# First two attention jobs scored, biased and exponentiated within the band's value projection

**Trace summary.** How to read it: one execution, slowest core, us unless ns; L and a number is a source line. 1 busy time by engine, 2 the same in 40 slices (tenths; PEclk the granted TensorE clock), 3 DMA queues, 4 the chain that set the end, 5 groups by cost and what they waited for, 6 DMA issues and landing times. The chain is left out here.

```text
span 714.5 us, 14008 instructions; the slowest of 8 cores (708.8 to 714.5 us)
## 1 busy us (share of the span) xinstructions
PE 660.3 (92%) x5853; PEld 611.9 (86%) x5853; DVE 373.0 (52%) x706; ACT 307.3 (43%) x504; POOL 25.1 (4%) x56
## 2 busy tenths in 40 slices
PE   3999999999999998997999887878899999999994
PEld 3999899899999998865787765778899999999994
DVE  3682440540304424418887565776867666646323
ACT  5561422321213310124986764765555444454320
POOL 1100000000000000004002000000000000000000
PEclk9999999999999999998999999999999999999998
DMA  8820532251313631597678745556256544636201
GB/s 254 263 87 34 164 75 89 70 151 55 105 45 103 222 104 39 137 278 219 200 212 181 207 136 178 205 182 222 74 172 209 179 176 170 224 140 243 82 1 63
DMA packets 48007, 106.28 MB, mean 149 GB/s; under 512 B 9552, under 2 KB 27616, under 8 KB 41520
## 3 DMA queue, kind: packets, MB, share of 16 engines
q1 hardware_dynamic: 47944, 105.38, 47.1%
HBM read 90.89 MB, written 14.48 MB: 147 GB/s over the span
## 5 line engine op out<-in xcount | busy, mean ns | idle before, releaser
L78 PE MATMUL frt_pp<-frt_xh,kept_split 128*128 128x264 f32 (+3 forms) x352 | 109.5, 311 | 12.2 <-DVE frt_xl L673 11.8
L80 PE MATMUL frt_pp<-frt_xh,kept_slab 128*128 128x264 f32 (+3 forms) x352 | 108.0, 307 | 0.0
L79 PE MATMUL frt_pp<-frt_xl,kept_split 128*128 128x264 f32 (+3 forms) x352 | 107.9, 306 | 0.0
L78 PE MATMUL frt_pp<-frt_wv_hi,frt_xh 128*128 128x260 f32 (+3 forms) x328 | 99.6, 304 | 1.9 <-DVE frt_wv_lo L679 1.9
L79 PE MATMUL frt_pp<-frt_wv_lo,frt_xh 128*128 128x260 f32 (+3 forms) x328 | 98.9, 302 | 0.0
L80 PE MATMUL frt_pp<-frt_wv_hi,frt_xl 128*128 128x260 f32 (+3 forms) x328 | 98.9, 301 | 0.0
L78 PEld LDWEIGHTS frt_pp<-frt_xh,kept_split 128*128 128x128 f32 x352 | 67.3, 191 | 15.1 <-issue 11.7
L2124 DVE TENSOR_TENSOR tail_wl<-kept_rows,tail_wh 128x2048 fp32r<-128x2048 f32 (+1 forms) x22 | 54.4, 2474 | 37.1 <-ACT tail_wh L2009 37.1
L665 DVE SCALAR_TENSOR_TENSOR kept_more<-frt_pp,frt_rrow 128x512 f32<-128x512 f32 (+3 forms) x32 | 19.1, 599 | 102.1 <-PE frt_pp L80 101.8
L79 PEld LDWEIGHTS frt_pp<-frt_xl,kept_split 128*128 128x128 f32 x352 | 67.6, 192 | 2.9
L80 PEld LDWEIGHTS frt_pp<-frt_xh,kept_slab 128*128 128x128 f32 x352 | 67.4, 192 | 3.0
(11 more groups left out here) (332 smaller groups left out, 1526.1 us busy)
## 6 DMA issues: line engine op xcount, KB each, us to landing
kept_rows<-in_w_gu SPq DMA_DIRECT2D x15, 1024.0 KB, 4.8
kept_raw<-in_w_slab SPq DMA_DIRECT2D x24, 512.0 KB, 5.0
kept_rows<-mid_neg_c SPq DMA_DIRECT2D x8, 1024.0 KB, 11.1
kept_rows<-in_x_ctx SPq DMA_DIRECT2D x7, 1024.0 KB, 10.6
kept_raw<-in_w_gu SPq DMA_DIRECT2D x7, 1024.0 KB, 4.8
kept_rows<-in_w_dn SPq DMA_DIRECT2D x5, 1408.0 KB, 6.0
kept_raw<-in_w_dn SPq DMA_DIRECT2D x3, 1408.0 KB, 5.8
out_va<-kept_more SPq DMA_DIRECT2D x16, 256.0 KB, 2.2
```

What stands on the lines that cost most here:

```text
L78: nc.tensor.matmul(out, a_hi(k), b_hi(k), start=(k == 0), stop=False, skip_group_check=True)
L79: nc.tensor.matmul(out, a_hi(k), b_lo(k), start=False, stop=False, skip_group_check=True)
L80: last = nc.tensor.matmul(out, a_lo(k), b_hi(k), start=False, stop=(k == kk - 1), skip_group_check=True)
```

**Old kernel.**

| | before |
|---|---|
| time, median of 3 runs | 717.3 us (717.07 to 717.43) |
| the profiled execution's time | 716.53 us |
| its span, slowest core | 714.5 us |
| spans of the 8 cores | 708.8 to 714.5 us |
| TensorE matmul busy | 660.3 us (92%) |
| VectorE busy | 373.0 us (52%) |
| ScalarE busy | 307.3 us (43%) |
| DMA moved | 106.28 MB |

**Task.**

```python
h = rmsnorm(x, norm_mix_pre); z = h @ w_in          # q_A k_A v_A forget_A q_B k_B v_B
logf = log_sigmoid(forget_A + b_forget)
c = cumsum(logf)
# group A, 8 heads of 64, query blocks of 128
s = q @ k.T * SCALE + (c[t] - c[s])                  # causal
p = softmax(s); o_A = p @ v
# group B: own chunk and 8 before, relative bias; then per-group rmsnorm,
mix = concat(norm(o_A), norm(o_B)) @ w_out
x = x + rmsnorm(mix); x = x + rmsnorm(SwiGLU(rmsnorm(x)))
```

**Patch.** Eight score groups (jobs 0 and 1, four groups each), with their biases and exponentials, are issued in `front` between the `vb` tiles: after `vb` tiles 2, 3, 4 and 5, two groups each. They write score banks that are the second halves of three projection banks and one spare bank; the biased scores go into the room where the first block's `x` halves lay, so VectorE begins after `vb` tile 1. The pieces are loaded ahead of `vb` and split on ScalarE after `vb` tiles 0 and 1; the bias is loaded from within `rows_out`. The value weights of `vb` are split after the `kb` tiles of half 0 rather than half 1 (the two halves alternate). `attend` leaves those scores, biases and exponentials out. In `tail`, rooms are shared with the earlier ones; one part of the first output weight is split later, output weight 2 is split ahead of the rescaled band halves, and the first two gate/up units use the high half of `h` before waiting for the low one.

```diff
@@ front
+        EARLY = {2: [(0, 0), (0, 1)], 3: [(0, 2), (0, 3)], 4: [(1, 0), (1, 1)], 5: [(1, 2), (1, 3)]}
...
+        S = [[pp[0][:, 1, :], pp[1][:, 1, :]], [pp[2][:, 1, :], plf[:]]]
...
-                    sp.dma_start(neg_c, ncp).then_inc(s_out, 16)
-                    sp.wait_ge(s_cs, 3)
-                    sp.dma_start(t["csum"], css).then_inc(s_out, 16)
-
-                def attention_in():
+                    sp.dma_start(neg_c, ncp).then_inc(l_neg, 16)
+                    sp.wait_ge(s_out, 16)
+                    sp.wait_ge(s_cs, 1)
+                    sp.wait_ge(l_neg, 16)
                     load_bias(sp, neg_c, kept, 0)
+                    sp.wait_ge(s_cs, 3)
+                    sp.dma_start(t["csum"], css).then_inc(s_out, 16)
...
+                def early_score(n, g):
+                    i = JOBS[n][2]
+                    k = S0[n] + g
+                    tiles = job_groups(n)[g]
+                    w = len(tiles) * P
+                    c0 = tiles[0] * P
+                    q = slice(i * P - OWN0, (i + 1) * P - OWN0)
+                    diag = tiles[-1] == i
+                    if k == 0:
+                        pe.wait_ge(s_lr, NR)
+                    pe.wait_ge(kept.piece_low, 2 + tiles[-1] // 4)
+                    if k >= 2:
+                        pe.wait_ge(kept.biased, 2 * (k - 1))
+                    keys = [kept.split[:, x * SEQ + c0:x * SEQ + c0 + w] for x in range(2)]
+                    for x, (a, b) in enumerate(((kept.q_high, keys[0]), (kept.q_high, keys[1]), (kept.q_low, keys[0]))):
+                        for e in range(2):
+                            r = slice(64 * e, 64 * e + 64)
+                            last = nc.tensor.matmul(S[e][k % 2][:, :w], a[r, q], b[r, :], start=(x == 0), stop=(x == 2 and not diag),
+                                                    skip_group_check=True)
...
+                    if kind == "vb" and i in EARLY:
+                        for n, g in EARLY[i]:
+                            early_score(n, g)
...
-                    if kind == "vb" and i >= 2:
-                        for x in range(2 * (i - 2), min(2 * (i - 2) + 2, PIECE0[1])):
+                    if kind == "vb" and i < 2:
+                        for x in range(3 * i, min(3 * i + 3, PIECE0[1])):
                             split_high(x)
+                    if kind == "vb" and i in (4, 5):
+                        early_exps(i - 4)
                     if (kind, b) == ("kb", 0):
                         lf_out(i)
-                    if (kind, b) == ("kb", 1):
                         w_high(20 + i)
...
-                    if (kind, b) == ("kb", 1):
+                    if (kind, b) == ("kb", 0):
                         w_low(20 + i)
...
+                dve.wait_ge(s_tile, TILE_AT["vb", 0, 1] + 1)
+                dve.wait_ge(kept.bias[0], 32)
+                for n in range(2):
+                    for g, tiles in enumerate(job_groups(n)):
+                        k = S0[n] + g
+                        w, c = len(tiles) * P, tiles[0] * P
+                        dve.wait_ge(kept.scored, k + 1)
+                        for e in range(2):
+                            low = kept.nm[n][:, e:e + 1]
...
+                            nc.vector.tensor_tensor_reduce(kept.sx[n][:, e, c:c + w], S[e][k % 2][:, :w],
+                                                           kept.rows[:, e * SEQ + c:e * SEQ + c + w], -1.0,
+                                                           3.0e38 if g == 0 else low, ALU.add, ALU.min, low).then_inc(kept.biased, 1)
@@ attend
                     if what == "score":
-                        score(n, g)
+                        if n > 1:
+                            score(n, g)
...
                 for x in pieces_of(1):
                     split_high(x)
-                for e in range(2):
-                    exps(0, e)
...
                     if what == "score":
-                        biased(n, g)
+                        if n > 1:
+                            biased(n, g)
...
-        FIRST_AT = {(NJOB - 2, 1): 0, (NJOB - 1, 0): 1, (NJOB - 1, 1): 2}
-        FIRST_LOW_AT = {(NJOB - 1, 0): 0, (NJOB - 1, 1): 1}
+        FIRST_AT = {(NJOB - 1, 0): 0, (NJOB - 1, 1): 1}
+        FIRST_LOW_AT = {(NJOB - 1, 1): 0}
@@ tail
-        SPLIT_AFTER = {0: 2, 2: 3, 3: 4, 5: 5}
+        SPLIT_AFTER = {0: 3, 3: 4, 5: 5}
...
+                units = [(slabs(GATE0 + j), pg[2 * (j % AHEAD) + a][:, 0:T], a) for j in range(2) for a in range(2)]
                 for k in range(KD):
+                    pe.wait_ge(s_hh, k + 1)
+                    for (_, h_w, l_wt), out, a in units:
+                        nc.tensor.matmul(out, h_w[:, a, k, :], hh[k], start=(k == 0), stop=False, skip_group_check=True)
+                        nc.tensor.matmul(out, l_wt[:, a, k, :], hh[k], start=False, stop=False, skip_group_check=True)
                     pe.wait_ge(s_hl, k + 1)
-                    for j in range(2):
-                        last = gate_up(j, k)
-                        if k == KD - 1:
+                    for x, ((_, h_w, _), out, a) in enumerate(units):
+                        last = nc.tensor.matmul(out, h_w[:, a, k, :], hl[k], start=False, stop=(k == KD - 1), skip_group_check=True)
+                        if k == KD - 1 and x % 2:
                             last.then_inc(s_pgu, 1)
...
                 w_high(1)
                 band_factor()
+                w_high(2)
                 rescaled_high()
...
                 w_low(1)
                 rescale()
+                w_low(2)
                 rescaled_low()
```

More of the change, by code:

```diff
@@ L140, in front @@
         wv_hi, wv_lo = (m.sb(f"wv_{x}", [P, KD, VF], F32R) for x in ("hi", "lo"))
-        xh = [m.sb(f"xh{u}", [P, KD, w], F32R) for u, w in enumerate(WIDTHS)]
-        xl = [m.sb(f"xl{u}", [P, KD, w], F32R) for u, w in enumerate(WIDTHS)]
+        xh, xl = ([kept.rooms[:, x * KD * BLK:(x + 1) * KD * BLK].rearrange("p (k t) -> p k t", k=KD), m.sb(name, [P, KD, WIDTHS[1]], F32R)]
+                  for x, name in enumerate(("xh1", "xl1")))
         scratch = kept.rows
@@ L145, in front @@
         wf = m.sb("wf", [P, KD, H])
+        S0 = counted(score_count(n) for n in range(NJOB))
+        E0 = counted(1 if is_stream(n) else 2 for n in range(NJOB))
+        EARLY = {2: [(0, 0), (0, 1)], 3: [(0, 2), (0, 3)], 4: [(1, 0), (1, 1)], 5: [(1, 2), (1, 3)]}
         so = [kept.more[:, u * WIDTHS[1]:(u + 1) * WIDTHS[1]] for u in range(NSO)]
@@ L181, in front @@
         st = kept.stored
+        l_neg = m.sem("bias_rows_stored")
         (l_g, l_f, l_bf, l_rel, l_mask, l_cs, s_c, s_sq, s_red, s_tot, s_var, s_rms, s_dg, s_row, s_rr, s_xh, s_xl, s_wh, s_wl, s_fh, s_fl,
@@ L295, in rows_in, with pieces_in @@
                     sp.dma_start(cs[:, 0:PAST_A], t["cache_logf"]).then_inc(l_cs, 16)
[L297 to L300, removed]
-                    sp.dma_start(neg_c, ncp).then_inc(s_out, 16)
-                    sp.wait_ge(s_cs, 3)
-                    sp.dma_start(t["csum"], css).then_inc(s_out, 16)
-                def attention_in():
+                def pieces_in():
                     sp.wait_ge(s_wl, SLABS)
@@ L311, in attention_in, with rows_out @@
                         load_piece(sp, t, kept, x)
-                    sp.wait_ge(s_out, 48)
+                def rows_out():
+                    sp.wait_ge(s_lr, NR)
+                    sp.dma_start(t["lfT"], lf_row[:, OWN0:]).then_inc(s_out, 16)
+                    sp.wait_ge(s_scan, 3)
+                    sp.dma_start(neg_c, ncp).then_inc(l_neg, 16)
+                    sp.wait_ge(s_out, 16)
+                    sp.wait_ge(s_cs, 1)
+                    sp.wait_ge(l_neg, 16)
                     load_bias(sp, neg_c, kept, 0)
+                    sp.wait_ge(s_cs, 3)
+                    sp.dma_start(t["csum"], css).then_inc(s_out, 16)
                 def next_in(i):
@@ L324, in next_in @@
                     if i == 5:
+                        sp.wait_ge(s_out, 32)
                         load_bias(sp, neg_c, kept, 1)
@@ L354, in _ @@
                         rows_out()
-                    if (kind, i) == ("vb", 1):
-                        attention_in()
                     if kind == "vb" and i >= 2:
@@ L365, in _ @@
                         load_w(22 + i)
+                        if i == GW // P - 1:
+                            pieces_in()
             @block.gpsimd
@@ L477, in product @@
                         last.then_inc(s_tile, 1)
+                def early_score(n, g):
[17 more added lines that the diff above has]
+                                                    skip_group_check=True)
+                    if diag:
+                        for x in range(2):
+                            for e in range(2):
+                                r = slice(64 * e, 64 * e + 64)
+                                last = nc.tensor.matmul(S[e][k % 2][:, w - P:w], kept.below[r, x, :], kept.above[r, x, :], start=False,
```

(67 more changed lines are left out.)

**Effect.** New time over old: 0.9918, so faster.

The kernel takes 710.48 us (median of 9 runs) against 717.03 us before (median of 10): a ratio of 0.9918, 95% interval 0.9896 to 0.9939, that is 4.4 to 7.5 us faster. Executions in which the cores of one die ran at a lower granted clock and took over 1% longer are left out of every time and ratio given here. The profiled execution took 709.76 us, its slowest core spans 707.7 us, and the cores' spans are 698.3 to 707.7 us.

A forecast was written before the change was run, and what follows sets the result against it. TensorE, 92% busy, was taken to bound the kernel, so only its idle and slowed time could be won: 2.1 + 1.9 + 1 + 1 + 1 = 7.0 us, less 0.5 us of stalls, 6.5 us, giving 710.8 us (707.3 to 714.8).

The forecast's parts named there:

- The tail: Behind attention: taking the high halves first shortens a 3.5 us wait by about 1 us; output weight 2 counts nothing.
- the clock: Behind the seam: fewer gaps keep the granted clock up; of about 7 of 25 us at half speed, 1 us is won.
- The idle time at the seam: Around the seam: 2.1 of 2.9 us of scores' waits for biases and 1.9 us for value weights go, less 0.5 us stalls.
- the value weights: In the band's values: TensorE's 1.9 us wait for these weights goes, as they are split a tile earlier.
- the moved scores: Early scores in the band's values: some 8.6 us of matmul, which stay and only change place.
- Job 0: Attention's start: VectorE and ScalarE free of biases and exponentials, VectorE still setting the pace; 1 us of idle time won.
- the strongest way to the other side: Early scores: bias lands 6 us behind the third tile, splits stall job 0 by 3 us; 719 us, slower given 0.06.
- VectorE as nearly full behind the seam: From 320 to 345 us, behind the seam: TensorE works 18.7 of 25 us and VectorE has almost no free time.

**Why the prediction was right, and where it was not.**

**The main cause.** The kernel before stood for 11.8 us (mean of the eight cores) between its last projection matmul and attention's first turn, the transposition of the first exponentials: the meeting of all engines that ends the projections, the scores of two jobs, and their waits, with nothing to interleave. The change takes all three steps of these jobs (scores, biases, exponentials) out of that stretch, which falls to 1.5 us, the meeting alone. The projection of the band's values grows by only 5.1 us, although the scores went into it, because a 1.9 us wait for the low halves of its own weights, now split a tile earlier, went out of it. With only this, and everything behind the start of attention in its old order, the kernel took 710.14 us (0.9906 of before, 0.9887 to 0.9924); with everything but this 0.9988 (0.9974 to 1.0001). The time predicted was 710.8 us, measured 710.48 us.

**The total is right; not all of its terms are, and that they add up is in part luck.** The tail lost 1.0 us where 1 us was to be won, and what the clock gave at the seam it took back in job 0 (below). Against that, the stretch from job 8 to attention's end, which was in no term, came out 2.5 us shorter, in part by waits for cached keys that differ between executions. With the old order in the tail and at attention's end, and the rest of the change kept, the time was the same to 0.3 us (710.14 us).

**The idle time at the seam (the border between projections and attention), forecast 2.1 us for scores waiting for biases and 1.9 us for the value weights, less 0.5 us of new stalls.** From the last band-key matmul to the first turn TensorE's idle time fell from 5.7 to 2.0 us on the mean, 3.7 us against the 3.5 us forecast, with 0.4 to 1.0 us of stalls on four cores and none shown on the others. The stages fell by more, from 53.5 to 48.3 us: the moved scores, forecast as 8.6 us that stay, were 7.6 to 8.9 us of matmul before and 6.8 to 7.1 us in their new place. Two things were not in the reasoning. First, the term holds only because the exponentials moved as well: with them left in attention, the first turn waited 5.9 us behind ScalarE's five splits and one exponential, and the kernel took 714.92 us. Before, the exponential of job 0 had lain beneath the scores of job 1; with the scores alone moved, that cover went with them. Second, the value weights were worth more than their 1.9 us: with their splits put back alone the kernel took 713.68 us, 3.2 us more. The projection's stage grew by 2.2 us and job 0 by 1.1 us, where VectorE's wait for the second pair's bias on the profiled core was 3.3 us in place of 2.5 us; on three cores 3.4 us at 1.2 GHz followed the wait in the projection. The page Perfetto Trace Analysis of the Trainium skill says, under Optimization Strategies, to work on those engines that keep an idle TensorE waiting on the critical path; the traces agree, the 5.9 us with late exponentials being ScalarE's.

**The clock, forecast 1 us from fewer gaps.** This step failed as it was put. By the records of the granted clock, TensorE spent 4.7 us a core at 1.2 GHz from the last band-key matmul to the end of job 1 before, and 4.7 us after. It moved: before, 2.1 us of it fell before the first turn, 2.1 us in job 0 and 0.4 us in job 1; after, all of it falls in job 0, behind the 1.5 us meeting and the waits for the second pair's splits and bias. By the two levels, 2.1 us at half speed are an estimated 1 us of lost work: the early scores save it by running at full speed, and job 0 has as much more half-speed time. What that costs job 0 only its cores show: the one with none took 9.5 us, three with 3.4 us at 1.2 GHz and no wait for the bias 10.2 to 10.3 us.

**Job 0, forecast 1 us faster with VectorE free.** Measured 0.4 us, from 11.7 to 11.3 us on the mean, with 9.5 to 13.3 us by core; in the kernel with the seam's part alone, whose job 0 is the same, it was 1.2 us. The relief was there, but on five of the eight cores VectorE then waited 0.3 to 2.5 us for the second pair's bias, which is issued behind a projection tile that now comes later. With that bias loaded one tile sooner, job 0 took 9.8 to 10.3 us on every core, 1.5 us below before on the mean: the forecast's microsecond, and more, was there to be had. The prediction named a late bias as the strongest way to the other side, but for the first pair, where it cost at most 1.0 us. It also read VectorE as nearly full behind the seam, which in its own rows is 19.7 of 25 us. The page DMA: Bandwidth & Descriptors of the Trainium skill says, in its Rules for kernel authors, to issue a transfer early and wait for it late; the traces agree, the waits of 0.3 to 2.5 us in job 0 being gone with the sooner issue.

**The tail, forecast 1 us faster from taking the high halves first, and nothing for the rest.** This step failed in its sign: from attention's last matmul to the first down product the kernel takes 172.3 us, 1.0 us more than before. The wait before the first gate/up products did shrink, from 3.5 to 2.8 us, and the 2.7 us wait for output weight 2 went, but they came back as 4.6 us at the sum of squares (0.5 us before): the products were done sooner, and the chain of evictions, splits and squares on ScalarE and VectorE was not. Up to the first gate/up product the loss is 0.3 us, 0.5 us for the later splits at attention's end less 0.3 us for the new order. The other 0.7 us lie in the gate and up products: 134.8 us before, 135.5 us after, 135.2 to 135.7 us in the five experiments made from the changed kernel, with the old order of the first units too, and 134.5 us in the kernel before with the new order. So they come with the seam's part, not with the order. The traces show no idle time of TensorE there, and the clock does not account for it: on cores with about 3 us at 1.2 GHz the stretch takes 134.0 to 134.2 us in the two kernels without the seam's part and 134.6 to 134.8 us in the six with it. Through what it comes is open.

**Not forecast: attention's end.** The last two jobs fell from 10.7 to 8.5 us, and in every kernel with the new places of ScalarE's splits of the first output weight and of the first group's high halves they take 8.5 us; with these moves undone they took 10.2 us, with a 2.0 us wait of TensorE's turns for ScalarE's copies on the profiled core. The moves were not tried one by one. By stages this more than offsets the tail's loss; in the time, both together gave about 0.9 us when made alone (0.9988, 0.9974 to 1.0001), which cannot be told from none.

**What to carry to other kernels.**

When a start-up stretch of one stage is moved under the full engine of the stage before, move its whole chain up to what the next stage first waits for: here scores and biases without the exponentials kept only 2.2 of 6.6 us, no more than an unrelated wait may account for. Then look at every transfer that was issued by position in the old order; a tile that comes later issues its loads later too, and the next stage pays. And a wait that goes at one product of a stage is won only if the sum at the stage's end comes sooner: here 2.7 us went and 4.6 us came.

**What the runs showed that was not expected.**

The meeting of all engines between projections and attention costs TensorE 1.5 us on every core and in every kernel where it is not covered by another wait (1.51 us from the last projection matmul to the first turn). The time at 1.2 GHz around it was the same, 4.7 us a core, although 3.7 us of idle time went; what changed was the work on which it fell. In single executions of the experiments it was 3.4 to 4.7 us where no wait was put back, and 8.1 and 8.5 us where the value weights or the exponentials came late, so these late steps brought half-speed time besides their own wait. The gate and up products take 0.4 to 0.9 us longer in all six kernels in which the scores are early, at the same count and shapes, than in the kernel before (135.2 to 135.7 against 134.8 us); no run isolates the cause.
